# Order of the softmax work in the causal attention: both heads' turns ahead of the next scores, value products one unit later

### What does this kernel compute?

```python
def block(args):                       # fox_prompt
    qi, cqi, bi = args
    s = jnp.einsum('bqhd,bkhd->bhqk', qi, k).astype(jnp.float32) * scale
    s = s + cqi[..., :, None] - ck[:, :, None, :]      # ck: cumulated log forget gates
    p = jax.nn.softmax(jnp.where(mask, s, -jnp.inf), axis=-1)
    return jnp.einsum('bhqk,bkhd->bqhd', p.astype(v.dtype), v)
...
def mix_out(y_conv, y_fox, y_mem, out_norm_g, w_out):
    y = jnp.concatenate([_normalize(y_conv), _normalize(y_fox), _normalize(y_mem)], axis=-1)
    y = (y * out_norm_g.astype(jnp.float32)).astype(y_conv.dtype)
    return y @ w_out
...
xp = xp + mix_out(y_conv, y_fox, y_mem, out_norm_g[l], w_out[l])
xp = xp + swiglu(rmsnorm(xp, norm2_g[l]), w_gate[l], w_up[l], w_down[l])
```

### What was edited?

Four things are reordered, on all engines alike. PE turns both heads of unit k ahead of the scores of unit k+1, and the order in which the two turn banks are taken follows. VectorE writes all four low parts of unit k ahead of the maxima of unit k+1, and the closing of a pair (`pair_out`) moves from ahead of the maxima to behind them. The products over the values move a unit later, behind the next scores; the second head's product of part 2 moves another one later in the middle pairs. Since the weights of part 2 then live longer, they get their own place in the middle pairs (`weights_at`), in the tiles that later hold the output projection's left sides. The high and low parts of those (`early_high`, `late_high`) and of the first output tiles, which were spread over units 8 to 11, therefore move to the last two units. No product, turn or copy is added or taken away.

```diff
--- before.py
+++ after.py
@@ -118,12 +118,11 @@
 
     out = ["gate", ("cum", 0), ("cum", 1), ("cum", 2), ("cum", 3), ("mem", 0, 0), ("mem", 0, 1), ("mem", 1, 0), ("mem", 1, 1)]
     for k in range(UNITS):
-        out += [("fox", k, 0, 0), ("fox", k, 0, 1)]
+        out += [("fox", k, 0, 0), ("fox", k, 0, 1), ("fox", k, 1, 0), ("fox", k, 1, 1)]
         if k == 0:
             out += [("mem_scale", 0), ("mem_scale", 1)]
         elif part_of(k) == 0:
             out += [("scale", pair_of(k) - 1, 0), ("scale", pair_of(k) - 1, 1)]
-        out += [("fox", k, 1, 0), ("fox", k, 1, 1)]
         if k == EARLY_SUMS_AT:
             out += ["early_sums"]
         if k == EARLY_ROWS_AT:
@@ -219,6 +218,16 @@
         y_hi = {k: halves((EARLY_Y, LATE_Y)[n // 4] + N * (n % 4), N) for n, k in enumerate(MIXED)}
         y_lo = {k: halves((EARLY_Y, LATE_Y)[n // 4] + N * (4 + n % 4), N) for n, k in enumerate(MIXED)}
         a_hi, a_lo = halves(0, FT, N), halves(FT * N, FT, N)
+
+
+        def weights_at(k, e):
+
+            if part_of(k) == 2 and pair_of(k) < FH // 2 - 1:
+                at = (EARLY_Y, LATE_Y)[e]
+                return halves(at, HALF_BLOCKS, P), halves(at + HALF_BLOCKS * P, HALF_BLOCKS, P)
+            some = slice(P * (part_of(k) > 0), P * (part_of(k) > 0) + P)
+            return tuple(v[:, :, some] for v in turned_weights(e))
+
         h2_hi, h2_lo = halves(VALUES, KT, N), halves(VALUES + KT * N, KT, N)
 
         def ring_at(i):
@@ -818,16 +827,15 @@
                     n, part = pair_of(k), part_of(k)
                     if part == 0:
                         act.wait_ge(s.weighed, weighed_at(n - 1, 0, e) if n else MEM_ITEMS)
-                    elif part == 1 and n:
+                    elif part == 2 and n == FH // 2 - 1:
+                        act.wait_ge(s.weighed, weighed_at(n, 0, e))
+                    elif part == 2 and n:
                         act.wait_ge(s.weighed, weighed_at(n - 1, 1, e))
-                    elif part == 2:
-                        act.wait_ge(s.weighed, weighed_at(n, 0, e))
                     for g in range(2):
                         u = TURNS.index(("fox", k, e, g))
                         take_turn(u)
                         skip = HD * g if part != 1 else 0
-                        at = P * (part > 0) + skip
-                        act.activation(turned_weights(e)[0][:, 4 * g:4 * g + 4, at:P * (part > 0) + P],
+                        act.activation(weights_at(k, e)[0][:, 4 * g:4 * g + 4, skip:],
                                        ps[:, turn_bank(u), :].rearrange("p (b c) -> p b c", b=4)[:, :, skip:], ACT.Copy).then_inc(s.turn_act, 1)
 
                 def weights_high_mem(m, e):
@@ -880,7 +888,6 @@
                 def late_high(k):
 
                     act.activation(y_hi[k], y[:, k, :], ACT.Copy, scale=gains[:, 2, k:k + 1]).then_inc(s.y_hi, 1)
-                    mixed_square(k)
 
                 def row_turn(g):
                     u = TURNS.index(("early_rows", g))
@@ -913,6 +920,7 @@
                 for k in range(UNITS):
                     n, part = pair_of(k), part_of(k)
                     weights_high(k, 0)
+                    weights_high(k, 1)
                     if k == 0:
                         rows_of_scales_mem()
                         keys_high(0, 1)
@@ -922,10 +930,10 @@
                     if part == 1:
                         if n + 1 < FH // 2:
                             keys_high(n + 1, 0)
-                        values_high(n, 1)
                     if part == 2:
                         act.wait_ge(s.offset, n + 1)
                         act.activation(offset[:, n % 2, 2:4, :], offset[:, n % 2, 0:2, :], ACT.Exp).then_inc(s.offset_exp, 1)
+                        values_high(n, 1)
                         if n + 1 < FH // 2:
                             keys_high(n + 1, 1)
                     if k == 1:
@@ -937,20 +945,27 @@
                         act.wait_ge(s.y_head, 1)
                         for y_part in EARLY[2:]:
                             mixed_square(y_part)
-                    if part == 2 and n:
+                    if k == UNITS - 1:
                         act.wait_ge(s.y_head, 1 + n)
-                        act.wait_ge(s.y_sum, 1)
+                        mixed_square(LATE[n - 1])
+                    if k == UNITS - 1:
                         late_high(LATE[n - 1])
-                    if k == EARLY_ROWS_AT + 2:
+                    if k == UNITS - 2:
+                        act.wait_ge(s.weighed, weighed_at(n - 1, 1, 1))
                         early_high(EARLY[:2])
-                    if k == EARLY_ROWS_AT + 3:
-                        early_high(EARLY[2:])
-                    if k >= UNITS - 2:
-                        tile_high(EARLY_T + k - UNITS + 2)
-                    weights_high(k, 1)
+                        tile_high(EARLY_T)
                     if k + 1 < UNITS:
                         expose(k + 1, 0)
                         expose(k + 1, 1)
+                    if part == 2 and 0 < n < FH // 2 - 1:
+                        act.wait_ge(s.y_head, 1 + n)
+                        act.wait_ge(s.y_sum, 1)
+                        mixed_square(LATE[n - 1])
+                    if k == UNITS - 2:
+                        early_high(EARLY[2:])
+                        late_high(LATE[0])
+                        late_high(LATE[1])
+                        tile_high(EARLY_T + 1)
                     if k == EARLY_ROWS_AT:
                         row_turn(0)
                         row_turn(2)
@@ -958,6 +973,7 @@
                 rows_of_scales(FH // 2 - 1)
                 act.wait_ge(s.y_head, 1 + FH // 2)
                 late_high(LATE[3])
+                mixed_square(LATE[3])
                 tile_high(EARLY_T + 3)
                 tile_high(LATE_T)
                 row_turn(1)
@@ -1311,8 +1327,7 @@
                         u = TURNS.index(("fox", k, e, g))
                         dve.wait_ge(s.turn_act, taken_by_act(u + 1))
                         skip = HD * g if part != 1 else 0
-                        at = P * (part > 0) + skip
-                        to, hi = (v[:, 4 * g:4 * g + 4, at:P * (part > 0) + P] for v in reversed(turned_weights(e)))
+                        to, hi = (v[:, 4 * g:4 * g + 4, skip:] for v in reversed(weights_at(k, e)))
                         dve.tensor_tensor(to, ps[:, turn_bank(u), :].rearrange("p (b c) -> p b c", b=4)[:, :, skip:], hi.bitcast(F32), ALU.subtract).then_inc(s.turn_dve, 1)
 
                 def weights_low_mem(m, e):
@@ -1418,50 +1433,49 @@
                 weights_low_mem(1, 1)
                 for k in range(UNITS):
                     n, part = pair_of(k), part_of(k)
+                    if k == UNITS - 1:
+                        early_low(EARLY[2:])
+                        late_low(LATE[0])
+                        late_low(LATE[1])
+                        tile_low(EARLY_T + 1)
                     weights_low(k, 0)
+                    weights_low(k, 1)
                     if part == 0 and n:
                         keys_low(n, 1)
-                    if part == 2:
-                        values_low(n, 1)
-                    if k == 1:
-                        pair_out_mem()
-                    elif part == 1:
-                        pair_out(n - 1)
                     if part == 2:
                         offsets(n)
                     if k == EARLY_ROWS_AT + 1:
                         normed(EARLY)
-                    if k == UNITS - 1:
-                        early_low(EARLY[2:])
                     if k == 3:
                         dve.wait_ge(s.out_small, 16 * 6)
                         dve.wait_ge(s.y_sq, 4)
                         dve.wait_ge(s.mv_lo, 2)
                         dve.tensor_tensor(ssg[:, 0, :], sq4[:, 0, :], sq4[:, 1, :], ALU.add)
                         dve.tensor_tensor(ssg[:, 2, :], sq4[:, 2, :], sq4[:, 3, :], ALU.add).then_inc(s.y_sum, 1)
-                    if part == 0 and n >= 2:
-                        late_low(LATE[n - 2])
                     if k == 3 * PARTS:
                         dve.wait_ge(s.y_sq, 6)
                         dve.tensor_tensor(ssg[:, 1, :], sq4[:, 0, :], sq4[:, 1, :], ALU.add)
                     if k + 1 < UNITS:
                         top_of(k + 1, 0)
                         top_of(k + 1, 1)
-                    weights_low(k, 1)
                     if part == 0:
                         values_low(n, 0)
                         if n == 0:
                             keys_low(n, 1)
                     if part == 1 and n + 1 < FH // 2:
                         keys_low(n + 1, 0)
+                    if k == 1:
+                        pair_out_mem()
+                    elif part == 1:
+                        pair_out(n - 1)
                     if k == EARLY_SUMS_AT:
                         mixed_variance("early_sums", (0, 2))
                     if part == 2:
                         scales_of(n)
```

(34 more changed lines are left out.)

### What does the profiler show before the change?

One profiled execution on the slowest core, in us unless ns is written; L12 is line 12 of the kernel. 1 busy time (PEld: TensorE's weight loads), 2 busy tenths in 40 slices (PEclk: granted clock), 3 DMA queues, 4 the chain that ended last, 5 costly groups with the idle time before them and its releaser, 6 DMA issues.

```text
span 675.9 us, 13300 instructions; the slowest of 8 cores (661.9 to 675.9 us)
## 1 busy us (share of the span) xinstructions
PE 599.3 (89%) x4765; PEld 574.7 (85%) x4765; DVE 424.0 (63%) x775; ACT 295.1 (44%) x534; POOL 96.1 (14%) x108
## 2 busy tenths in 40 slices
PE   3898979998899999986887887998799999999994
PEld 3897977998899999984776675897799999999993
DVE  3786646363665775565766687766576667664452
ACT  5537423143141340356665567454354444443430
POOL 0102024344315355300000000000000000000000
PEclk9999889999999999997978698878899999999998
DMA  8999493636445544125000402343366556666601
GB/s 219 275 297 278 86 288 118 188 98 194 142 145 186 156 126 116 48 19 78 1 1 1 188 1 64 94 122 98 124 212 190 175 179 185 177 172 193 184 23 63
DMA packets 38802, 93.01 MB, mean 138 GB/s; under 512 B 13074, under 2 KB 19234, under 8 KB 37314
## 3 DMA queue, kind: packets, MB, share of 16 engines
q1 hardware_dynamic: 33922, 74.73, 38.8%
q0 software_dynamic: 4816, 17.43, 8.8%
HBM read 89.51 MB, written 2.65 MB: 136 GB/s over the span
## 4 chain that ended last, share of the span: by engine, by line
PE 55%; DVE 17%; issue 11%; DMA 8%; POOL 5%; ACT 4%; DVEq 1%; POOLq 0%; SPq 0%; ACTq 0%
PE ps L1589 15%; PE ps L1590 14%; PE ps L1591 14%; DMA on_chip_plain<-cache_k,on_chip_page_at 4%; DVE on_chip_split L1027 3%; POOL on_chip_plain L573 3%; PE ps L1791 3%; PE ps L1805 3%; DMA on_chip_plain<-cache_v,on_chip_page_at 2%; PE ps L1872 2%; DVE on_chip_split L1316 2%; DVE on_chip_split L1034 2%; DVE on_chip_plain L1142 2%; POOL on_chip_plain L554 1%; ACT on_chip_split L830 1%
## 5 line engine op out<-in xcount | busy, mean ns | idle before, releaser
L1589 PE MATMUL ps<-on_chip_split 128*128 128x258 f32 (+3 forms) x1232 | 358.7, 291 | 35.6 <-DVE on_chip_split L1034 22.0
L1590 PE MATMUL ps<-on_chip_split 128*128 128x258 f32 (+3 forms) x1232 | 355.1, 288 | 0.0
L1591 PE MATMUL ps<-on_chip_split 128*128 128x258 f32 (+3 forms) x1232 | 354.6, 288 | 0.0
L1589 PEld LDWEIGHTS ps<-on_chip_split 128*128 128x128 f32 x1232 | 239.7, 195 | 39.2 <-issue 39.0
L1590 PEld LDWEIGHTS ps<-on_chip_split 128*128 128x128 f32 x1232 | 240.3, 195 | 0.0
L1591 PEld LDWEIGHTS ps<-on_chip_split 128*128 128x128 f32 x1232 | 239.6, 194 | 0.0
L1034 DVE TENSOR_TENSOR on_chip_split<-on_chip_plain,on_chip_split 128x1024 fp32r<-128x1024 f32 (+1 forms) x92 | 110.0, 1201 | 63.7 <-ACT on_chip_split L689 63.4
L689 ACT ACTIVATE on_chip_split<-on_chip_plain 128x1024 fp32r<-128x1024 f32 (+1 forms) x92 | 93.7, 1033 | 38.1 <-PE ps L1591 35.6
L541 POOL TENSOR_TENSOR on_chip_roots<-on_chip_roots,on_chip_minus_half 128x2 f32<-128x2 f32 (+2 forms) x14 | 12.1, 863 | 431.6 <-DVE on_chip_roots L1541 223.7
L573 POOL TENSOR_TENSOR on_chip_plain<-on_chip_plain 128x512 f32<-128x512 f32 x34 | 43.0, 1266 | 32.3 <-ACT on_chip_sample_top L768 11.6
L1805 PE MATMUL ps<-on_chip_ident,on_chip_plain 128*128 128x128 f32 x192 | 30.0, 300 | 19.2 <-DVE on_chip_split L1316 17.4
(11 more groups left out here) (246 smaller groups left out, 565.9 us busy)
## 6 DMA issues: line engine op xcount, KB each, us to landing
on_chip_plain<-w_ff SPq DMA_DIRECT2D x44, 512.0 KB, 4.1
on_chip_plain<-w_own SPq DMA_DIRECT2D x16, 512.0 KB, 8.9
on_chip_plain<-x_keys SPq DMA_DIRECT2D x8, 1024.0 KB
on_chip_plain<-key_rows SPq DMA_DIRECT2D x16, 512.0 KB
on_chip_plain<-w_down SPq DMA_DIRECT2D x16, 512.0 KB, 4.1
on_chip_plain<-w_out SPq DMA_DIRECT2D x8, 512.0 KB, 5.7
on_chip_plain<-w_down SPq DMA_DIRECT2D x8, 384.0 KB, 3.8
on_chip_plain<-w_v SPq DMA_DIRECT2D x1, 2048.0 KB, 13.4
```

The source lines that it names most:

```text
L1589: pe.matmul(out, w_hi, x_hi, start=first and k == 0, stop=False)
L1590: pe.matmul(out, w_hi, x_lo, start=False, stop=False)
L1591: mm = pe.matmul(out, w_lo, x_hi, start=False, stop=last and k == n - 1)
```

### What were the times without the change?

| | |
|---|---|
| time, median of 3 | 671.68 us (671.67 to 696.85) |
| the profiled execution | 677.41 us, span of its slowest core (core 3) 675.9 us |
| spans of the cores | 661.9 to 675.9 us, granted clock 0.944 to 0.958 |
| PE busy | 599.3 us (89%) |
| DVE (VectorE) busy | 424.0 us (63%) |
| ACT (ScalarE) busy | 295.1 us (44%) |
| POOL (GpSimd) busy | 96.1 us (14%) |
| turns of the attention's weights (L1805) | 305.05 to about 428 us of the span |

### Did it help?

Slower: a run takes 2.8% more time than it did.

The changed kernel took 691.52 us (median of 4, 690.18 to 695.19) against 674.31 us of the kernel before (median of 4, 671.67 to 696.85). The ratio is 1.0277, 95% interval 1.0199 to 1.0355. It is taken from fast runs alone, since in some executions the cores of one die run at a lower clock and the time is some per cent longer. Run once more on another occasion the changed kernel gave 1.035 (1.027 to 1.0431): a loss by both, and by the second clearly over 2%. The forecast of 675 us, 666 to 683, missed it.

The account below looks back on a forecast made before the run. It took a chain of latencies in the attention, with no engine full, as the bound: +3 us over ten intervals and 1.5 at the end, rounded down to 671.7 + 3 = 675 us, range 666 to 683.

Parts of the forecast that it names:

- The comparison with the kernel before: In the attention, three intervals of a pair: 34 us in the new order against 32 to 33; over ten intervals +3 us.
- The chain of a unit at full clock: In the attention, scores wait for the unit's whole chain: 9.9 + 10.8 + 10.2 = 30.9 us a pair.
- The clock: In the attention, PE still idles 2 to 3 us in one piece, then runs at half clock: 1 us added an interval.
- Rounding down: At the final sum: rounded down to 671.7 + 3 = 675 us, for steps that may overlap better.
- What stands behind the last unit: At the attention's end: high and low parts heaped ahead of the last unit's turns add 1.5 us.
- The gain it allowed for: In the attention: removed waits save about 2.3 us a pair; products, 2.47 us a head, fill PE during maxima and exponentials.

### Why was the prediction wrong: the new order was summed nearly right, the old one was not?

The main cause of the outcome: the scores of the next unit now stand behind the turns of both heads, and the second head's turns wait for a bank that ScalarE and VectorE must first empty. Maxima, exponentials, copies, turns and scores form one chain in every unit, where before the next scores ran beside the second head's part. The ten intervals between ends of scores, from unit 1 to unit 11, grew from 100.1 to 116.0 us (medians of the cores). With the order of the turns alone put back they took 97.6 us and the kernel 677.19 us, 1.003 of the kernel before; with the turns in a row as the only change they took 123.9 us and the kernel 706.43 us, ratio 1.0504. How much of the growth is the scores' place and how much the wait for the bank, no run separates.

The intervals one by one, in us, on the slowest core before and after, and on the core of the kernel with added products whose clock stayed at 1.00:

| from unit to unit | 1-2 | 2-3 | 3-4 | 4-5 | 5-6 | 6-7 | 7-8 | 8-9 | 9-10 | 10-11 | sum |
|---|---|---|---|---|---|---|---|---|---|---|---|
| before | 9.9 | 9.5 | 12.4 | 6.3 | 12.7 | 13.9 | 7.9 | 11.4 | 12.4 | 6.3 | 102.8 |
| after | 11.8 | 12.5 | 9.9 | 11.7 | 13.2 | 14.1 | 10.7 | 12.9 | 9.8 | 9.5 | 116.0 |
| after, products added in PE's waits | 9.7 | 9.9 | 9.8 | 9.6 | 10.9 | 12.5 | 9.4 | 12.6 | 10.7 | 9.5 | 104.7 |

**The comparison with the kernel before: the step that failed.** The prediction put a pair of heads, three intervals, at 34 us in the new order, which makes 113 us for ten, near the measured 116.0. But it set this against "32 to 33 us" a pair in the old order and scaled the difference to ten intervals, +3 us. The 33 us came from one pair of the slowest core, units 4 to 7, 6.4 + 12.7 + 14.0 = 33.1 us. Units 1 to 4 and 7 to 10 of that core took 31.8 and 31.7 us. The tenth interval isn't a third of a pair either: it was one of the two shortest, 6.3 us. So the ten took 102.8 us on this core and not 110, and 100.1 by the median of the cores. The difference to the 113 us summed for the new order is 13 us; the prediction made it 3. Slowest core against slowest core, the change cost 2.3, 6.0 and 1.7 us in the three pairs and 3.2 us in the tenth interval.

**The chain of a unit at full clock: right in total.** The prediction summed 30.9 us for three units at full clock, 103 us for ten. The one core whose clock stayed at 1.00 took 104.7 us. Of the single intervals, set against 9.9, 10.8 and 10.2 us in turn, the worst was 2.3 us longer. In the pair that the prediction compared with, the changed kernel took 38.9 us, not 34. In its last interval (14.1 us) a group of small products for sums of squares takes 1.44 us of PE, which the sum for the new order left out, while the 14.0 us of the old order held it.

**The clock: right in size.** The prediction added 1 us an interval because PE's waits of 2 to 3 us had been followed by half clock. With added products in PE's waits the median of the ten intervals was 9.8 us shorter. The two levels are plain in the changed kernel's rows: the eight turns of a head take 1.06 us at 2.4 GHz, and 1.94 us at 1.2 GHz behind a wait of 3.29 us. The page "TensorE: Matmul & The Clock Gate" of the Trainium skill, in its part on the HAM clock gate, says that the gate follows how busy PE has been recently; the kernel with the added products agrees, with 0.96 in that stretch against 0.81.

**Rounding down.** From 4.5 us the sum was rounded to 3, "for steps that may overlap better". Nothing in the rows spoke for that, and the ten intervals came out above the sum, not below it.

**What stands behind the last unit: mis-sized and half missed.** The prediction gave 1.5 us for high and low parts heaped ahead of the last turns. From the last scores to the late sums of squares the changed kernel takes 29.2 us, the kernel before 22.1. Of these 7.1 us, 5.3 are the late low part of the last values, for which PE waited 3.26 us on the slowest core; with those values split between the two heads' copies the part took 23.9 us. The prediction didn't follow that move, though the diff has it. The remaining 1.8 us, about what was forecast, weren't taken apart by a run.

**The gain it allowed for.** The products over the values a unit late do fill PE while the softmax runs: with them and the later closing of a pair the turns in a row cost 16 us of the ten intervals, without them 24. With the turns in their old order, late products and the later closing of a pair together make the ten intervals some 2 us shorter (97.6 against 100.1 us), and the kernel no faster (1.003, 0.9989 to 1.0071; with the last values earlier too 0.9999, 0.9957 to 1.0041).

With the chain's 113 us set against 100 and 1.5 us behind it, the same argument would have given 672 + 13 + 1.5 = 686 us, an estimate; the 5.6 us that the part behind the attention cost beyond the forecast are not in it.

### What carries over to other kernels?

When an order of work replaces another, sum both orders over the same stretch, whole and on the median core, and not the new one against a piece of the old that is scaled up. Two steps in a row on one engine are only cheap if what stands between them is: here a turn bank had to be emptied by two other engines first, with PE waiting, while in the old order the next scores filled that time. If a producer is moved for the sake of the loop, look at its last turn too, where nothing runs beside it.

### What did the runs show of the hardware that was not expected?

Idle time of PE costs something again behind it: 100 useless products of 512 columns, put where PE waited, made the changed kernel's attention 9.8 us shorter, by a granted clock of 0.96 in place of 0.81; PE idled 29.4 us in that stretch without them. And the clock makes equal programs differ between cores. In the kernel before, the ten intervals took 97.6 us on two cores and 102.8 to 103.3 on three others, with the same instructions: PE idled 19 to 20 us on all five, but the granted clock was 0.88 on the two and 0.83 to 0.84 on the three, and PE was busy 78.3 us against 82.9 to 83.4. So one core's trace can lie 3% off the median in such a stretch.
